# Adding the decay bias of the forgetting attention with TensorE products instead of VectorE additions

**Profiler page.** One profiled execution on the slowest core, in us unless ns is written; L12 is line 12 of the kernel. 1 busy time (PEld: TensorE's weight loads), 2 busy tenths in 40 slices (PEclk: granted clock), 3 DMA queues, 4 the chain that ended last, 5 costly groups with the idle time before them and its releaser, 6 DMA issues.

```text
span 1242.3 us, 18041 instructions
## 1 busy us (share of the span) xinstructions
PE 1212.7 (98%) x7360; PEld 1067.1 (86%) x7360; DVE 775.0 (62%) x871; ACT 608.9 (49%) x681; POOL 3.5 (0%) x10
## 2 busy tenths in 40 slices
PE   5999999999999999999999999999999999999997
PEld 4979999888888888999888788998988878899995
DVE  5566785575455576554548877555476877755455
ACT  4555554555454454444356645444445654544441
POOL 0000000000000000000000000000000000000000
PEclk9999999999999999999999999999999999999999
DMA  5653334454465536545436454645546444565550
GB/s 201 225 196 137 136 138 164 144 187 148 169 234 186 198 119 225 199 173 200 171 137 217 165 205 138 235 170 197 189 155 220 154 160 188 174 217 185 190 181 34
DMA packets 33596, 219.28 MB, mean 177 GB/s; under 512 B 3952, under 2 KB 6016, under 8 KB 7936
## 3 DMA queue, kind: packets, MB, share of 16 engines
q1 hardware_dynamic: 32896, 216.31, 49.3%
q0 software_dynamic: 640, 2.11, 0.5%
HBM read 217.34 MB, written 1.06 MB: 176 GB/s over the span
## 4 chain that ended last, share of the span: by engine, by line
PE 86%; DVE 7%; DMA 3%; ACT 2%; issue 1%; SPq 0%; DVEq 0%; ACTq 0%
PE gps L1343 32%; PE gps L1382 8%; PE gps L1390 8%; PE gps L1383 8%; PE aps L1382 7%; PE aps L1383 7%; PE aps L1390 7%; DMA raw<-w 3%; DVE w_lo L740 2%; ACT w_hi L329 2%; PE aps L1505 1%; PE aps L1408 1%; DVE rs L887 1%; DVE B L897 1%; DVE B L838 1%
## 5 line engine op out<-in xcount | busy, mean ns | idle before, releaser
L740 DVE TENSOR_TENSOR w_lo<-raw,w_hi 128x2048 fp32r<-128x2048 f32 x196 | 448.7, 2291 | 272.2 <-ACT w_hi L329 271.5
L329 ACT ACTIVATE w_hi<-raw 128x2048 fp32r<-128x2048 f32 x196 | 374.4, 1911 | 219.1 <-PE aps L1390 101.5
L1343 PE MATMUL gps<-R_hi,w_hi 128*128 128x256 f32 x736 | 192.5, 283 | 0.0
L1343 PE MATMUL gps<-R_hi,w_lo 128*128 128x256 f32 x736 | 192.3, 283 | 0.0
L1382 PE MATMUL aps<-w_hi,Q_hi 128*128 128x512 f32 x416 | 162.2, 390 | 0.5 <-DVE Q_lo L1113 0.5
L1383 PE MATMUL aps<-w_lo,Q_hi 128*128 128x512 f32 x416 | 162.2, 390 | 0.0
L1343 PE MATMUL gps<-R_lo,w_hi 128*128 128x256 f32 x736 | 147.6, 283 | 0.0
L1343 PE MATMUL gps<-H_hi,w_hi 128*128 128x256 f32 x512 | 136.7, 288 | 5.9 <-ACT H_hi L364 5.9
L1343 PEld LDWEIGHTS gps<-R_hi,w_lo 128*128 128x128 f32 x736 | 141.2, 192 | 0.8
L1343 PEld LDWEIGHTS gps<-R_hi,w_hi 128*128 128x128 f32 x736 | 141.1, 192 | 0.8
L1343 PE MATMUL gps<-H_hi,w_lo 128*128 128x256 f32 x512 | 134.9, 285 | 0.0
(11 more groups left out here) (212 smaller groups left out, 1477.6 us busy)
## 6 DMA issues: line engine op xcount, KB each, us to landing
raw<-w SPq DMA_DIRECT2D x196, 1024.0 KB, 4.8
B<-rows SPq DMA_DIRECT2D x4, 1024.0 KB, 4.8
B<-turns POOLq DMA_DIRECT2D x4, 512.0 KB, 7.1
B<-x_t SPq DMA_DIRECT2D x2, 512.0 KB, 4.6
B<-mem_t SPq DMA_DIRECT2D x1, 1024.0 KB, 8.9
B<-x SPq DMA_DIRECT2D x1, 1024.0 KB, 7.3
out<-B SPq DMA_DIRECT2D x4, 256.0 KB, 2.0
B<-con SPq DMA_DIRECT2D x1, 896.0 KB, 8.9
```

The lines of the kernel that those rows point to most:

```text
L329: act.activation(w_hi[:, ring(l), :], raw[:, raw_slot(l), :], ACT.Copy)\
L740: dve.tensor_tensor(w_lo[:, ring(l), :], raw[:, raw_slot(l), :], w_hi[:, ring(l), :].bitcast(F32), ALU.subtract)\
L1343: return pe.matmul(gps[:, bank_, nt * T:(nt + 1) * T], w[:, r, c:c + P], op[:, k, :], start=start, stop=stop, skip_group_check=True)
```

**Old kernel.**

| | before |
|---|---|
| median of 3 runs | 1244.07 us (1242.45 to 1331.63) |
| profiled execution | 1244.07 us |
| its span | 1242.3 us |
| PE busy | 1212.7 us (98%), 7360 products |
| PEld busy | 1067.1 us (86%) |
| DVE busy | 775.0 us (62%) |
| ACT busy | 608.9 us (49%) |
| POOL busy | 3.5 us (0%) |
| chain that ended last | PE 86%, DVE 7%, DMA 3%, ACT 2%, issue 1% |
| mean granted TensorE clock | 0.997 |

**Reference program.**

```python
log_f = jax.nn.log_sigmoid((f_logit + b_forget).astype(jnp.float32))

def fox_attention(q, k, v, log_f):
    c = jnp.cumsum(log_f.astype(jnp.float32), axis=1).transpose(0, 2, 1)
    ...
    def block(args):
        i, q_i, c_i = args
        scores = jnp.einsum('bqhd,bkhd->bhqk', q_i, k).astype(jnp.float32) * scale
        bias = c_i[..., :, None] - c[..., None, :]
        causal = key_pos[None, :] <= q_pos[:, None]
        logits = jnp.where(causal, scores + bias, -jnp.inf)
        p = jax.nn.softmax(logits, axis=-1)
        return jnp.einsum('bhqk,bkhd->bqhd', p.astype(v.dtype), v)
```

**Change tried.** TensorE adds the bias into the same PSUM tile as the scores: a matrix `picks`, which has ones in row h for head h and zeros elsewhere, multiplies the 8 rows of the decays. The decays are split in a rounded part and a rest, as the weights are. VectorE adds only the mask, in one operation. The way through DRAM goes, and so does the GpSimd program. The transposes of the rotated tiles are made in pairs after steps 7 and 11, in other PSUM banks, and the rotations and `fox_scale` have other places in VectorE's order. The load of half 18 (`LFFN`) comes after the wait for `rn_o` and the load of the layer norm's rows.

```diff
@@ SyncE
                 load_pair(8)
-                load(h0, LFFN, w2[ly * HALVES2 + LFFN])
                 sp.wait_ge(s["rn_o"], 2 * ly + 2)
                 load_rows(0)
-                load(h0, LFFN + 1, w2[ly * HALVES2 + LFFN + 1])
+                load_pair(9)
@@ tiles
         def rotated(u):
-            return aps[:, 3 if u == 3 else 2, :]
+            return aps[:, u % 2, :]
@@ ScalarE
                     split(h0, l0 + 32)
+                    act.wait_ge(s["gemm_done"], h0 + (l0 + 28))
+                    act.activation(picks, ident[0:FOX_HEADS, 0:FOX_HEADS].unsqueeze(2)
+                                   .to_broadcast([FOX_HEADS, FOX_HEADS, P]), ACT.Copy).then_inc(s["f_pick"], 1)
                     split(h0, l0 + 33)
...
+                    if l == LFQ:
+                        act.wait_ge(s["f_decay"], ly + 1)
+                        act.activation(decays_hi, decays, ACT.Copy).then_inc(s["f_dhi"], 1)
...
-                    if l in (7, 9, 11):
+                    if l in (7, 11):
                         rotated_out((l - 7) // 2)
-                    if l == 11:
-                        rotated_out(3)
+                        rotated_out((l - 7) // 2 + 1)
@@ VectorE
-                    dve.tensor_tensor_scan(decays, one_col[0:FOX_HEADS, :].to_broadcast([FOX_HEADS, T]),
-                                           gate_tmp, 0.0, ALU.mult, ALU.subtract).then_inc(s["f_decay"], 1)
+                    st.mark(dve.tensor_tensor_scan(decays[:, 128:384], one_col[0:FOX_HEADS, :].to_broadcast([FOX_HEADS, T]),
+                                                   gate_tmp, 0.0, ALU.mult, ALU.subtract))
+                    st.settle()
+                    dve.tensor_copy(decays[:, 0:128], decays[:, 128:256]).then_inc(s["f_decay"], 1)
+
+                def fox_decays_lo():
+                    dve.wait_ge(s["f_dhi"], ly + 1)
+                    dve.wait_ge(s["f_decay"], ly + 1)
+                    dve.tensor_tensor(decays_lo, decays, decays_hi.bitcast(F32), ALU.subtract)\
+                       .then_inc(s["f_dlo"], 1)
 
                 def fox_max(c):
...
-                    if c % 2 == 0:
-                        dve.wait_ge(s[f"f_in{c // 2}"], 16 * (ly + 1))
-                    heads = slice(2 * c, 2 * c + 2)
-                    scores = aps[:, 0:2, 0:384].rearrange("p h (t k) -> p h t k", t=3)
-                    masked = fl.rearrange("p h (t k) -> p h t k", t=3)
-                    st.mark(dve.tensor_tensor(masked[:, :, 0:2, :], scores[:, :, 0:2, :],
-                                              bias[:, heads, 0:1, :].to_broadcast([P, 2, 2, P]), ALU.add))
-                    st.mark(dve.tensor_tensor(masked[:, :, 2, :], scores[:, :, 2, :], bias[:, heads, 1, :], ALU.add))
-                    st.settle()
-                    diagonal = masked[:, :, 0:3:2, :]
-                    block_mask = causal[:, 0:P].unsqueeze(1).unsqueeze(1).to_broadcast([P, 2, 2, P])
-                    dve.tensor_tensor(diagonal, diagonal, block_mask, ALU.add).then_inc(s["fx_l"], 1)
+                    dve.tensor_tensor(fl, aps[:, 0:2, 0:384], causal.unsqueeze(1).to_broadcast([P, 2, 384]), ALU.add)\
+                       .then_inc(s["fx_l"], 1)
...
                 for l in range(LWO):
                     if l == LFV + 1:
                         fox_decays()
+                    if l == LFQ:
+                        fox_decays_lo()
+                    if 7 <= l <= 13 and l % 2:
+                        fox_out((l - 7) // 2)
                     if 4 <= l <= 10 and l % 2 == 0:
                         fox_max((l - 4) // 2)
-                    if 5 <= l <= 11 and l % 2:
-                        fox_scale((l - 5) // 2)
-                    if 7 <= l <= 13 and l % 2:
-                        fox_out((l - 7) // 2)
-                    if l in (5, 7, 9):
-                        rotate((l - 5) // 2)
-                    if l == LRG + 1:
-                        gated(0)
-                        gated(1)
                     if l == 12:
                         for h in range(RET_HEADS):
                             retention_mask(h)
                     if l <= LRV:
                         split(g0, p + l + 4)
-                    if l == 10:
-                        rotate(3)
+                    if l in (5, 6, 9, 10):
+                        rotate(l - 5 if l < 8 else l - 7)
+                    if 4 <= l <= 10 and l % 2 == 0:
+                        fox_scale((l - 4) // 2)
+                    if l == LRG + 1:
+                        gated(0)
+                        gated(1)
@@ GpSimd
-                pool.wait_ge(s["f_decay"], ly + 1)
-                pool.dma_start(turns[ly], decays).then_inc(s["f_out"], 16)
-                pool.wait_ge(s["f_out"], 16 * (ly + 1))
-                pool.dma_start(B6[:, 0:4, :], turns[ly:ly + 1, 0:4, :].to_broadcast([P, 4, T])).then_inc(s["f_in0"], 16)
-                pool.dma_start(B6[:, 4:8, :], turns[ly:ly + 1, 4:8, :].to_broadcast([P, 4, T])).then_inc(s["f_in1"], 16)
@@ TensorE
                 def fox_scores(c):
                     if c >= 1:
                         pe.wait_ge(s["fx_l"], ly * 4 + c)
+                    if c == 2:
+                        pe.wait_ge(s["rt_c"], ly * 4 + 2)
                     for hh in range(2):
                         q, k = (b[64 * hh:64 * hh + 64, c, :] for b in (fq, fk))
                         pe.matmul(aps[:, hh, 0:128], q[:, 0:128], k[:, 0:128], start=True, stop=False,
                                   skip_group_check=True)
-                        ins = pe.matmul(aps[:, hh, 128:384], q[:, 128:256], k, start=False, stop=True,
+                        pe.matmul(aps[:, hh, 128:384], q[:, 128:256], k, start=False, stop=False,
+                                  skip_group_check=True)
+                    if c == 0:
+                        pe.wait_ge(s["f_pick"], ly + 1)
+                        pe.wait_ge(s["f_dlo"], ly + 1)
+                    for hh in range(2):
+                        pick = picks[:, 2 * c + hh, :]
+                        pe.matmul(aps[:, hh, 0:384], pick, decays_hi, start=False, stop=False,
+                                  skip_group_check=True)
+                        ins = pe.matmul(aps[:, hh, 0:384], pick, decays_lo, start=False, stop=True,
                                         skip_group_check=True)
                     ins.then_inc(s["fx_s"], 1)
...
                     if c >= 1:
                         pe.wait_ge(s["fx_pt"], ly * 4 + c)
-                        pe.wait_ge(s["rt_c"], ly * 4 + (c if c < 3 else 4))
...
-                    if l in (7, 9, 11):
+                    if l in (7, 11):
+                        pe.wait_ge(s["fx_l"], ly * 4 + (l - 3) // 2)
                         turn_rotated((l - 7) // 2)
-                    if l == 11:
-                        turn_rotated(3)
+                        turn_rotated((l - 7) // 2 + 1)
```

More of the change, by code:

```diff
@@ L72, in settle, with build @@
         self.eng.wait_ge(self.sem, self.base + self.n)
-def build(nc, mem_t, x_t, x, w1, w2, rows1, rows2, rows3, par1, par2, con1, con2, turns, out):
+def build(nc, mem_t, x_t, x, w1, w2, rows1, rows2, rows3, par1, par2, con1, con2, out):
     with ExitStack() as ctx:
@@ L151, in build @@
         gate_tmp = soft[0:FOX_HEADS, 1, 0:T]
-        decays = rs[:, :, :].rearrange("p a t -> p (a t)")[0:FOX_HEADS, 256:512]
-        bias = B6[:, :, :].rearrange("p h (t k) -> p h t k", t=2)
+        decays = rs[:, :, :].rearrange("p a t -> p (a t)")[0:FOX_HEADS, 256:640]
+        picks = R_lo[0:FOX_HEADS, 0:4, :].rearrange("p a t -> p (a t)").rearrange("p (h q) -> p h q", h=FOX_HEADS)
+        decays_hi = R_hi[0:FOX_HEADS, 0:2, :].rearrange("p a t -> p (a t)")[:, 0:384]
+        decays_lo = R_hi[0:FOX_HEADS, 2:4, :].rearrange("p a t -> p (a t)")[:, 0:384]
         fl = spb[:, 0, :, :]
@@ L171, in build @@
             wf_hi_ready wf_lo_ready f_mm f_gate
-            f_sp f_decay f_out f_in0 f_in1 fx_s fx_l fx_max fx_e fx_p fx_t fx_pt fx_o fx_ohi fx_oe
+            f_pick f_sp f_decay f_dhi f_dlo fx_s fx_l fx_max fx_e fx_p fx_t fx_pt fx_o fx_ohi fx_oe
             rt_x rt_tr rt_c rg_sig rg_t rn_s rn_m rn_o gn_v gn_log gn_r gn_n gn_y gn_tr gn_hi gn_lo""".split()
@@ L1322, in _ @@
                     split(g0, p + HALVES2 + LFK)
-        @block.gpsimd
-        def _(pool):
-            for ly in range(LAYERS):
-                pool.wait_ge(s["f_decay"], ly + 1)
-                pool.dma_start(turns[ly], decays).then_inc(s["f_out"], 16)
-                pool.wait_ge(s["f_out"], 16 * (ly + 1))
-                pool.dma_start(B6[:, 0:4, :], turns[ly:ly + 1, 0:4, :].to_broadcast([P, 4, T])).then_inc(s["f_in0"], 16)
-                pool.dma_start(B6[:, 4:8, :], turns[ly:ly + 1, 4:8, :].to_broadcast([P, 4, T])).then_inc(s["f_in1"], 16)
         @block.tensor
@@ L1919 @@
     out = nc.dram_tensor("out", (T, D), F32, kind="ExternalOutput").ap()
-    turns = nc.dram_tensor("turns", (LAYERS, FOX_HEADS, T), F32, kind="Internal").ap()
```

(2 more changed lines are left out.)

**Predicted.** TensorE was taken as the limit, busy 61.64 of 62.00 us in the project-and-attend stage. 1244.1 + 5.6 (bias products) + 1.4 (waiting for the rotation) = 1251.1 us; predicted 1251 us, 8 times in 10 between 1246 and 1257 us.

**Outcome.** Change in run time: +1.2%.

The kernel became slower by about 1.2%: 1257.93 us median of 4 runs (1256.24 to 1258.7) against 1243.34 us, ratio 1.0118 with a 95% interval of 1.0098 to 1.0138. The run of 1331.63 us before counts in the median of 1243.34 us, but is left out of the ratio. The profiled execution took 1256.52 us, its span is 1254.7 us.

The account below looks back on a forecast made before the run.

Parts of the forecast that it names:

- The reordering adds a risk: After projection step 7, TensorE waits for VectorE's second rotation before the paired transposes: 0.7 us a layer, 1.4 us in all.
- The rotation: VectorE in step 6: mask, maxima, weight split and rotation, roughly 7 us, against 5.8 us of products in step 7.
- The products' price: Bias products on TensorE: 32 of 384 columns at 0.175 us each, 5.6 us, all on the path.
- The load that moved behind the row load: One weight load moves behind the layer norm's row load; its slack should hold, otherwise the upper end of the range.
- What was taken off: Work taken from VectorE, GpSimd or DMA queues in the project-and-attend stage buys at most 0.36 us a layer.

**Why the prediction was wrong.**

**The size and the range.** A slowdown of 7 us, to 1251 us with a range of 1246 to 1257 us, was forecast. The kernel took 1257.93 us, 14.6 us more than before (13.7 us more than the 1244.2 us of 13 later runs of it). The direction was right, the size half of what was measured.

**The main cause of the measured outcome** is two terms, each about half of the 14.3 us by which both layers grew in the trace. The first was forecast, at 5.6 us: 32 more products on an engine that has next to no idle time there took 7.1 us. The second was missed: the multiplications that empty the gate projection's PSUM banks (`gated`) went behind the weight subtraction of step 11 in VectorE's order. TensorE waited 2.7 us for them in each layer, and lost another 1.4 us at 1.2 GHz after the wait in layer 1; with what is lost at the edges of the waits it is 7.5 us. With these lines put back alone the kernel took 1250.79 us, 7.1 us less. With these lines moved alone in the kernel before, it took 1251.35 us, 7.2 us more.

**The step that failed** was "The reordering adds a risk": the prediction priced one move on VectorE, that of the rotation, whose result the paired transposes need after step 7, and allowed 1.4 us of waiting for it. For the multiplications of the gate, in the same diff, it asked neither who waits for their result nor what now stands ahead of them. The sum then had 1.4 us of waiting where 5.4 us arose, in another place, and no term for the clock. The price could be read in the kernel before: VectorE's 2.29 us subtraction stood just behind these multiplications, and TensorE had little slack (they ended at 705.71 us, and the product that needs the first of them started at 706.33 us, without a wait). What the order cost was more than the time of the work ahead, as the subtraction itself waits for ScalarE; VectorE idled 1.97 us in front of it in the kernel after.

**The rotation.** The prediction held roughly 7 us of VectorE's work up to the second rotation against 5.8 us of products and allowed 0.7 us of waiting a layer; why 0.7 us and not the difference of 1.2 us it doesn't say. None was measured. VectorE's timeline of the kernel after, step 6 of layer 0:

```profile
667.12 0.96 DVE L1196 TENSOR_TENSOR spb<-aps,B 128x768 f32<-128x768 f32 x1 [0.34 <-PE aps L1673]
...
669.24 2.28 DVE L746 TENSOR_TENSOR w_lo<-raw,w_hi 128x2048 fp32r<-128x2048 f32 x1
...
672.95 0.69 DVE L1234 TENSOR_TENSOR B<-B,soft 128x512 f32<-128x512 f32 x1
```

From the mask to the end of the rotation it was 6.5 us (667.12 to 673.64). TensorE began the transposes at 673.75 us, straight after the attention's values, without a wait, but only 0.1 us after the rotation ended; in layer 1 the margin was the same. The chain on VectorE was 0.5 us shorter than the roughly 7 us allowed, and the products for the attention's values (from 672.94 us on) gave TensorE another 0.8 us of work ahead of the transposes, which the prediction had not counted.

**The products' price** was forecast as 32 x 0.175 = 5.6 us, halfway between the spacings of 256 and 512 columns (0.18 us and 5.8 us by the 0.12 and 0.24 us read). Inside a group 0.17 to 0.18 us was measured, so contracting over only 8 rows saved nothing. But a group of four takes 0.89 us, not 0.70 us: its first product takes 0.28 us and its last 0.26 us to the next start. 8 groups are 7.1 us. This term was mis-sized by 1.5 us, as both edges of each group were left out. The Trainium skill (TensorEngine Tiling (Array Packing), Key Properties) says that a change of the tiling mode drains TensorE; the trace agrees in that the extra time lies at the borders alone (64 to 8 rows, 8 to 128 rows), but no run here separates a drain from other causes of the gaps. A first product of 512 columns behind transposes, with 128 rows on both sides, also took 0.32 us to the next start (704.56 to 704.88 us in the kernel after), where 0.23 us is usual. With the gate multiplications put back, leaving out the products as well took another 5.9 us off the median (6.4 us in the trace), not 7.1 us, partly because 0.5 us of waiting for the rotation came back, which they had covered.

**The load that moved behind the row load** of the layer norm was forecast to keep its slack. It lost it by a little: TensorE waits 0.9 us in the kernel after for the rounded output of the retention, while a wait of 0.5 us at the layer norm went. Putting the load back, beside the gate multiplications, took another 0.7 us off the median, less than the intervals can tell.

**What was taken off** the other engines (4.7 us of VectorE's time, the store and the loads of the decays) bought at most the 0.36 us a layer that TensorE idled there, as forecast: those two waits, 0.7 us in all, are gone in the kernel after. With the products left out too and the gate multiplications put back, the kernel took 1244.93 us, no less than the kernel before. The sum as measured: 7.1 us of products, 7.5 us of the gate multiplications' new place, 0.9 - 0.5 us for the load, and -0.7 us of waits for the rotation that ended, 14.3 us. The trace from the start of layer 0 to the end has 14.3 us too, the medians 13.7 to 14.6 us.

**What to carry to other kernels.**

When a change reorders an engine that isn't the bottleneck, list each moved instruction with the one that waits for it on the bottleneck, and look at what it now stands behind; the length of the work ahead counts, and so does that work's own wait. Here one pair of short multiplications, put behind a 2.29 us subtraction, cost as much as all the new products. And when work goes to a saturated engine to relieve one that has time to spare, price it with its edges: four products of 384 columns took 0.89 us between others, not four times 0.175 us.

**What the runs showed of the hardware that I had not expected.**

- A wait of 2.7 us had two prices. In layer 0 of the kernel after, TensorE idled 2.72 us behind dense products and the granted clock stayed at 1.00; the products started 0.23 us apart again. In layer 1 it idled 2.71 us, behind the same products, the granted clock was 0.75 from 1023 to 1024 us, the end of the wait, and 0.52 in the 3 us behind it, and the products started 0.43 us apart until about 1026.9 us, 1.4 us of loss. With the multiplications put back and the wait gone, the clock at that place was 1.00. The Trainium skill (TensorE: Matmul & The Clock Gate, Part 1) describes a gate that takes TensorE between 1.2 and 2.4 GHz by its recent activity; the trace agrees, with about 0.50 and 1.00 granted. Why it fell in one layer only isn't shown.
- Products that contract over 8 rows cost what their columns cost: 0.17 to 0.18 us for 384 columns, in line with 0.12 us for 256 and 0.24 us for 512 columns over 128 rows.
